# Wide products in runs, norm sums finished on GpSimd, and another order of work at latent attention's end

### Which function is being tuned?

```python
def rmsnorm(x, g):
    xf = x.astype(jnp.float32)
    y = xf * lax.rsqrt(jnp.mean(xf * xf, axis=-1, keepdims=True) + NORM_EPS)
    return (y * g.astype(jnp.float32)).astype(x.dtype)

def sqrelu_mlp(h, w1, w2):                      # first stack, 4 layers
    return jnp.square(jax.nn.relu(h @ w1)) @ w2

def swiglu(x, w13, w2):                         # second stack, 2 layers, twice in each
    gu = x @ w13
    gate, up = gu[..., :D_FF_2], gu[..., D_FF_2:]
    return (jax.nn.silu(gate) * up) @ w2
...
    y_mla = mla_branch(cq, ckv, kr, cos, sin, ...)   # causal softmax attention, 8 heads, then @ w_out
    g = jax.nn.sigmoid(gates.astype(jnp.float32)).astype(h.dtype)
    merged = g[..., :D_MODEL] * y_ssd + g[..., D_MODEL:] * y_mla
    h = h + merged @ w_o[l]
    h = h + 0.5 * swiglu(rms_norm(h, ln_ffn2[l]), ffn2_w13[l], ffn2_w2[l])
```

### What was edited?

Four things are put together. In `pe_wide` the sixteen products of one half strip no longer alternate: four 512-column products, then all eight of 256 columns, then the other four of 512; the spread of a norm's factor, where one is given, moves from after the fourth chunk to after the 256-column run. GpSimd adds all four pairs of squares and then the two halves to each other, and TensorE sums one chunk where it summed two of GpSimd's and two of ScalarE's. In latent attention the turn of the probabilities of step 2 comes ahead of the third gate product, and three banks of the attention's rows are turned inside the fourth gate product, the last inside the output product that follows. ScalarE's and VectorE's orders there are changed to match.

```diff
 def pe_wide(E, b0, s, between=None):
     n, a, b = pe_block(E, S, DC)
     for m in range(2):
-        c = slice(m * P, (m + 1) * P)
+        c, o = slice(m * P, (m + 1) * P), ps[:, b0 + m, :]
+
+        def both(ks):
+            for k in ks:
+                last = nc.tensor.matmul(o, a[:, k, c], ahl[:, k].rearrange("p a t -> p (a t)"), start=k == 0, stop=k == DC - 1)
+            return last
+        both(range(4))
         for k in range(DC):
-            last = mm2(ps[:, b0 + m, :], a[:, k, c], b[:, k, c], k, k == 0, k == DC - 1)
-            if between is not None and m == 0 and k == 3:
-                between()
+            nc.tensor.matmul(o[:, 0:S], b[:, k, c], ah[:, k], start=False, stop=False)
+        if between is not None and m == 0:
+            between()
+        last = both(range(4, DC))
         if m:
             ends(E, n, last, s)

-def pool_added(E, pairs):
-    for k in range(1, pairs):
+def pool_added(E):
+    for k in range(1, 4):
         E.eng.wait_ge(s_qd, E.next(s_qd, 1 if k > 1 else 2))
         if k > 1:
             E.eng.wait_ge(s_qa, E.sofar(s_qa))
-        op = nc.gpsimd.tensor_tensor(sqs, sqs if k > 1 else sq[:, 0:2, :], sq[:, 2 * k:2 * k + 2, :], ALU.add)
...
+        nc.gpsimd.tensor_tensor(sqs, sqs if k > 1 else sq[:, 0:2, :], sq[:, 2 * k:2 * k + 2, :], ALU.add).then_inc(s_qa, E.adds(s_qa))
+    E.eng.wait_ge(s_qa, E.sofar(s_qa))
+    nc.gpsimd.tensor_tensor(sqs[:, 0, :], sqs[:, 0, :], sqs[:, 1, :], ALU.add).then_inc(s_qr, E.adds(s_qr))

-def pe_added_sums(E, b, pairs):
+def pe_added_sums(E, b):
     E.eng.wait_ge(s_qr, E.next(s_qr))
-    for c in range(2):
-        for q in range(NT):
-            nc.tensor.matmul(ps[:, b, S + q:S + q + 1], sqs[:, c, q * P:(q + 1) * P], ones[:, 0:1], start=c == 0 and q == 0, stop=False)
-    for pair in range(pairs, 4):
-        E.eng.wait_ge(s_sq, E.next(s_sq))
-        for c in (2 * pair, 2 * pair + 1):
-            for q in range(NT):
-                last = nc.tensor.matmul(ps[:, b, S + q:S + q + 1], sq[:, c, q * P:(q + 1) * P], ones[:, 0:1], start=False, stop=c == 7 and q == 1)
+    for q in range(NT):
+        last = nc.tensor.matmul(ps[:, b, S + q:S + q + 1], sqs[:, 0, q * P:(q + 1) * P], ones[:, 0:1], start=q == 0, stop=q == 1)
     last.then_inc(s_ss, E.adds(s_ss))

 # TensorE, end of latent attention
-def gate(j):
+def gate(j, between=None):
     if j:
         E.eng.wait_ge(s_sg, sg + j)
-    pe_T(E, ah, al, 7, s_mm)
+    pe_T(E, ah, al, 7, s_mm, between=between)
...
 values(1)
+turn(2)
 gate(2)
-turn(2)
 values(2)
 turn(3)
-gate(3)
+
+def banks(m):
+    if m == 0:
+        E.eng.wait_ge(s_od, od + 3)
+        for b in range(3):
+            pe_turn_bank(E, b, orow)
+
+def last_bank(k):
+    if k == 2:
+        E.eng.wait_ge(s_od, od + 4)
+        pe_turn_bank(E, 3, orow)
+gate(3, banks)
 values(3)
-E.eng.wait_ge(s_od, od + 3)
-for b in range(3):
-    pe_turn_bank(E, b, orow)
...
-E.eng.wait_ge(s_od, E.sofar(s_od))
-pe_turn_bank(E, 3, orow)
-pe_pair(E, 4, s_md)
+pe_pair(E, 4, s_md, last_bank)

 # ScalarE, the same stretch
-def gate(b):
+def gate(b, turns=()):
     E.eng.wait_ge(s_mm, E.next(s_mm))
+    for t in turns:
+        turned(t)
     nc.scalar.activation(ge2[b][:, :, :], bank(7), ACT.Tanh, scale=0.5).then_inc(s_sg, E.adds(s_sg))
-    act_hi(E)
+    if not turns:
+        act_hi(E)
...
 exps(3)
+probs()
 gate(2)
 probs()
-probs()
-gate(3)
-for b in range(4):
-    turned(b)
-for _ in range(2):
+gate(3, range(3))
+turned(3)
+for _ in range(3):
     act_hi(E)

 # VectorE, the same stretch
 def turned(b):
     E.eng.wait_ge(s_uh, E.next(s_uh))
     for c in (2 * b, 2 * b + 1):
-        last = nc.vector.tensor_tensor(al[:, c, :], bank(b)[:, c % 2, :], ah[:, c, :].bitcast(F32), ALU.subtract)
-    last.then_inc(s_ol, E.adds(s_ol, 2))
+        nc.vector.tensor_tensor(al[:, c, :], bank(b)[:, c % 2, :], ah[:, c, :].bitcast(F32), ALU.subtract).then_inc(s_ol, E.adds(s_ol))
...
 out(2)
 dve_lo(E)
-dve_lo(E)
+for b in range(2):
+    turned(b)
 out(3)
-for b in range(4):
-    turned(b)
-for _ in range(2):
+turned(2)
+turned(3)
+for _ in range(3):
     dve_lo(E)
```

More of the change, by code:

```diff
@@ L456, in pe_freeing @@
             ends(E, n, last, s)
[L458 to L465, removed]
         def pe_wide(E, b0, s, between=None):
@@ L555, in pool_added @@
                     E.eng.wait_ge(s_qa, E.sofar(s_qa))
-                op = nc.gpsimd.tensor_tensor(sqs, sqs if k > 1 else sq[:, 0:2, :], sq[:, 2 * k:2 * k + 2, :], ALU.add)
[L557 to L560, removed]
-        def pe_added_sums(E, b, pairs):
-            E.eng.wait_ge(s_qr, E.next(s_qr))
-            for c in range(2):
-                for q in range(NT):
-                    nc.tensor.matmul(ps[:, b, S + q:S + q + 1], sqs[:, c, q * P:(q + 1) * P], ones[:, 0:1], start=c == 0 and q == 0, stop=False)
-            for pair in range(pairs, 4):
-                E.eng.wait_ge(s_sq, E.next(s_sq))
-                for c in (2 * pair, 2 * pair + 1):
-                    for q in range(NT):
-                        last = nc.tensor.matmul(ps[:, b, S + q:S + q + 1], sq[:, c, q * P:(q + 1) * P], ones[:, 0:1], start=False, stop=c == 7 and q == 1)
+                nc.gpsimd.tensor_tensor(sqs, sqs if k > 1 else sq[:, 0:2, :], sq[:, 2 * k:2 * k + 2, :], ALU.add).then_inc(s_qa, E.adds(s_qa))
+            E.eng.wait_ge(s_qa, E.sofar(s_qa))
+            nc.gpsimd.tensor_tensor(sqs[:, 0, :], sqs[:, 0, :], sqs[:, 1, :], ALU.add).then_inc(s_qr, E.adds(s_qr))
+        def pe_added_sums(E, b):
+            E.eng.wait_ge(s_qr, E.next(s_qr))
+            for q in range(NT):
+                last = nc.tensor.matmul(ps[:, b, S + q:S + q + 1], sqs[:, 0, q * P:(q + 1) * P], ones[:, 0:1], start=q == 0, stop=q == 1)
             last.then_inc(s_ss, E.adds(s_ss))
@@ L644, in act_scaled @@
                 if squares and c % 2:
-                    act_square(E, c // 2, xT[:, c - 1:c + 1, :], s_qd if c < 6 else s_sq)
+                    act_square(E, c // 2, xT[:, c - 1:c + 1, :], s_qd)
         def dve_scaled(E, gcol, c):
@@ L809, in pe_mlp @@
             pe_pair(E, 0, s_md, lambda k: pe_rows_later(E, k))
-            pe_added_sums(E, 7, 3)
+            pe_added_sums(E, 7)
             h(2, spread)
@@ L1541, in act_start @@
             for b in range(4):
-                act_square(E, b, xT[:, 2 * b:2 * b + 2, :], s_qd if b < 3 else s_sq)
+                act_square(E, b, xT[:, 2 * b:2 * b + 2, :], s_qd)
             act_hi(E)
@@ L1601, in pe_value_strip @@
         def pe_value_strip(E, b):
-            pe_added_sums(E, 3, 3)
+            pe_added_sums(E, 3)
             blk = pe_block(E, S, DC)
@@ L3263, in _ @@
             for layer in range(DEPTH):
-                pool_added(E, 3)
-                pool_added(E, 3)
+                pool_added(E)
+                pool_added(E)
             for _ in range(2 * DEPTH2):
-                pool_added(E, 3)
+                pool_added(E)
         @block.tensor
```

### Where does the old version spend its time?

How to read it: one execution, slowest core, us unless ns; L and a number is a source line. 1 busy time by engine, 2 the same in 40 slices (tenths; PEclk the granted TensorE clock), 3 DMA queues, 4 the chain that set the end, 5 groups by cost and what they waited for, 6 DMA issues and landing times.

```text
span 3055.7 us, 44834 instructions
## 1 busy us (share of the span) xinstructions
PE 2967.5 (97%) x18942; PEld 2663.0 (87%) x18942; DVE 2128.8 (70%) x2549; ACT 1517.6 (50%) x2040; POOL 39.8 (1%) x30
## 2 busy tenths in 40 slices
PE   9999998999999999999999999999999999999999
PEld 8888997888988899888988989989888898898988
DVE  5677776676657766676877876657778778764776
ACT  5543565434654355534544844545454466454543
POOL 0000000000000000000000000000000000000000
PEclk9999998999999999999999999999999999999999
DMA  7355451354444554355554534535546544352453
GB/s 233 125 166 196 143 177 56 126 196 165 153 138 165 194 169 139 111 197 187 184 196 154 167 127 138 152 104 180 185 165 199 179 152 141 126 165 97 164 195 110
DMA packets 381975, 482.47 MB, mean 158 GB/s; under 512 B 33009, under 2 KB 330143, under 8 KB 381776
## 3 DMA queue, kind: packets, MB, share of 16 engines
q1 hardware_dynamic: 380616, 477.22, 47.5%
q0 software_dynamic: 560, 2.13, 0.2%
q10 hardware_dynamic: 600, 0.27, 0.0%
HBM read 478.47 MB, written 1.08 MB: 157 GB/s over the span
## 4 chain that ended last, share of the span: by engine, by line
PE 85%; DVE 9%; ACT 5%; issue 2%; DMA 0%; DVEq 0%; ACTq 0%
PE ps L425 18%; PE ps L427 17%; PE ps L426 17%; PE ps L464 15%; PE ps L465 7%; DVE wl L408 3%; ACT wh L398 2%; PE ps L463 2%; PE ps L462 1%; PE ps L1377 1%; DVE ar L2689 0%; PE ps L1197 0%; DVE ar L1307 0%; PE ps L714 0%; DVE sm L1312 0%
## 5 line engine op out<-in xcount | busy, mean ns | idle before, releaser
L408 DVE TENSOR_TENSOR wl<-raw,wh 128x2048 fp32r<-128x2048 f32 x456 | 1038.4, 2282 | 424.9 <-ACT wh L398 424.8
L398 ACT ACTIVATE wh<-raw 128x2048 fp32r<-128x2048 f32 x456 | 863.1, 1901 | 479.4 <-PE ps L427 240.2
L464 PE MATMUL ps<-ahl,wh 128*128 128x512 f32 x1904 | 684.0, 398 | 0.0
L425 PE MATMUL ps<-ahl,wh 128*128 128x256 f32 x1928 | 564.5, 293 | 21.6 <-DVE ahl L653 8.7
L426 PE MATMUL ps<-ahl,wh 128*128 128x256 f32 x1928 | 555.0, 288 | 0.0
L427 PE MATMUL ps<-ahl,wl 128*128 128x256 f32 x1928 | 554.5, 288 | 0.0
L465 PE MATMUL ps<-ahl,wl 128*128 128x256 f32 x1904 | 534.7, 281 | 0.0
L464 PEld LDWEIGHTS ps<-ahl,wh 128*128 128x128 f32 x1904 | 358.6, 188 | 76.5
L425 PEld LDWEIGHTS ps<-ahl,wh 128*128 128x128 f32 x1928 | 379.2, 197 | 33.3 <-issue 21.3
L426 PEld LDWEIGHTS ps<-ahl,wh 128*128 128x128 f32 x1928 | 379.7, 197 | 0.3 <-issue 0.2
L427 PEld LDWEIGHTS ps<-ahl,wl 128*128 128x128 f32 x1928 | 379.0, 197 | 0.0
(11 more groups left out here) (409 smaller groups left out, 4087.0 us busy)
## 6 DMA issues: line engine op xcount, KB each, us to landing
raw<-in_ffn_w SPq DMA_DIRECT2D x264, 512.0 KB, 4.2
raw<-in_mlp_w SPq DMA_DIRECT2D x256, 512.0 KB, 4.3
raw<-in_w_in SPq DMA_DIRECT2D x124, 512.0 KB, 4.4
raw<-in_da_w_in SPq DMA_DIRECT2D x48, 512.0 KB, 5.3
raw<-in_ple_gate_w SPq DMA_DIRECT2D x32, 512.0 KB, 4.4
raw<-in_w_ssd_out SPq DMA_DIRECT2D x32, 512.0 KB, 4.3
raw<-in_fox_w_in SPq DMA_DIRECT2D x24, 512.0 KB, 4.6
raw<-in_nsa_w_in SPq DMA_DIRECT2D x20, 512.0 KB, 4.7
```

What stands on the lines that cost most here:

```text
L398: nc.scalar.activation(wh[:, slot, 0:sizes[n]], raw[:, slot, 0:sizes[n]], ACT.Copy).then_inc(s_hi, E.adds(s_hi))
L408: nc.vector.tensor_tensor(wl[:, slot, 0:sizes[n]], raw[:, slot, 0:sizes[n]], wh[:, slot, 0:sizes[n]].bitcast(F32), ALU.subtract).then_inc( ...
L425: nc.tensor.matmul(o, wa, xa, start=start, stop=False)
L464: nc.tensor.matmul(o, wa, both, start=start, stop=False)
```

### How long did it take before?

| | before |
|---|---|
| device time, median of 3 | 3057.65 us (3055.53 to 3057.67) |
| profiled execution: its own time / its span | 3057.54 us / 3055.7 us |
| TensorE busy (matmul) | 2967.5 us, 97% |
| VectorE busy | 2128.8 us, 70% |
| ScalarE busy | 1517.6 us, 50% |
| GpSimd busy | 39.8 us, 1% |
| granted TensorE clock, mean | 0.983 |

### Did it help?

Change in run time: -1.0%.

The changed kernel takes 3025.8 us (median, 3024.88 to 3027.83) against 3057.66 us before: ratio 0.9897, 95% interval 0.9885 to 0.9908, so 31.9 us less. The profiled execution spans 3024.2 us against 3055.7.

The account below looks back on a forecast made before the run. The prediction took TensorE, busy for 2967.5 of 3055.7 us, to bound the kernel. Its terms gave 3057.65 - 12 (wide products) - 15 (norms) - 12 (latent attention's end), about 3019 us, range 3009 to 3036.

Parts of the forecast that it names:

- Latent attention's end: End of latent attention, two layers: covering TensorE's waits of 2.53 and 2.98 us and the clock loss wins 12 us.
- Norms: Sums of twelve norms on TensorE: four records instead of 16, 1.7 us down to about 0.45, win 15 us.
- Wide products in runs: MLP half strips, 272 of them: like-width products in runs win some 0.045 us per half, 12 us.
- The slower side: Norms: GpSimd's longer chain stalls TensorE about 3 us each where adds take 2.6, ending near 3066 us; slower 0.03.

### Why was the prediction right in its sum and wrong in its terms?

The kernel before took 3057.66 us, the forecast was 3019 us (3009 to 3036), and the change measured 3025.8 us, ratio 0.9897 (0.9885 to 0.9908). The main cause of the 31.9 us is that TensorE, busy for 97% of the span before and after, no longer stands idle at latent attention's end: with the old order there put back alone, the kernel took 3042.71 us, 16.9 us more. Alternating the wide products again cost 9.3 us (3035.07 us), the old sums of the norms 4.9 us (3030.67 us). The three add up to 31.1 us; each is uncertain by some 5 us, so this shows no large effect of the parts on each other, and no more.

- *Latent attention's end, forecast 12 us, measured 13 to 17.* The mechanism was right: TensorE waited 2.53 us for the copy of turned probabilities and 2.98 us for the last normalised output, and in the changed trace the second wait is gone and 0.4 us at most is left of the first. In total the waits of these two lines fell from 12.5 to 1.4 us. From the kernel before to the changed one the two stretches past latent attention shrank by 17.4 us; with the old order put back alone they grew by 13.5 us. The forecast's size lies below both, because the clock loss was read in one layer only, and the sum then discounted: behind the second wait the granted clock was at its lower level, 1.2 GHz, for 3.4 us in that layer but for 6.8 us in the other, 5 us of time together, and after the change it was whole in both stretches. With the old order put back, one layer had no such stretch and was still 6.2 us longer, so 11 to 12 us of this term are waits and the rest is clock that varies.

- *Norms, forecast 15 us, measured about 5.* This is the step that failed. TensorE's part was sized rightly: 20.5 us of sums became 4.8. That all of it would reach the end was wrong, in two places. Ahead of the sums, TensorE now waits for GpSimd, 3.5 us more in all; the forecast had its adds done in time from one norm of an MLP, where they were, and did not look at the other norms. In three of them, two attention inputs and the first gated MLP, the third add took 5.54 us and not 1.29, and in the kernel's first norm two adds took over 3 us each.

  Behind the sums the chain of root, reciprocal, spread and rectified blocks had next to no slack: the first hidden block was ready 0.1 us before TensorE took it up, and 0.1 us also lies between the two where TensorE waits. With the old sums the stretch to the second matrix took 6.12 us without a wait, with the new ones 6.84 and a wait of 0.56 us. The four gated MLPs lost 0.2 to 0.8 us each on the same chain at the spread. With the old sums put back alone, the 3.5 us ahead and 6.6 us behind were gone.

  The two traces show why the chain could not move up with the sums: ScalarE takes the root behind a high part of a weight block, so that in the MLP the root starts 0.58 us earlier against the start of the sums where TensorE is done 1.33 us earlier, and in a gated MLP, with a table load in between, no earlier at all (2.71 us after the start of the sums, before and after). No run moved that high part, so this link is read and not tested. That a change of VectorE's queue order frees the MLPs is shown. Two runs moved a low part of 2.3 us on VectorE, and issued the spread in the gated MLPs later, both with the new sums: with the low part behind the first hidden block, the stretch was 6.12 us again and the kernel took 3020.31 us; with it only behind the spread factor's copy, 8.16 us and 3032.13 us.

- *Wide products in runs, forecast 12 us, measured about 7, and some 2 more from the later spread.* The direction was right. The forecast set the price of a half strip in runs from the spacings in long runs of one width, 2.77 us, and took 0.045 us as won; its own numbers (2.82 less 2.77, less 0.01 for two changes of width) give 0.04, or 11 us. A half strip fell from 2.820 to 2.793 us, 0.027, because the 512-column products between two runs of 256 columns start 0.230 us apart on average and not 0.227 as in a long run; why they do stays open. On 272 halves 0.027 us are 7 us. With the products in turn again the spread of a norm's factor stands earlier in TensorE's stream, and the stretches behind the sums took 2.7 us more.

- *The slower side.* The forecast named GpSimd's longer chain on TensorE's path as the likeliest way to be slower, at about 3 us a norm where an add takes 2.6 us. By its own rows the price is 0.7 us: an add of 2.6 and half a one of 1.3 behind the last square at 167.88 end at 171.8, and the sums' place was 171.11. The chain did come on the path, but only in four of twelve norms, with 1.8 us at most; the forecast's price for it was far too high, and its place in the main sum, none, too low.

The errors of the terms (1 to 5 us too little, 10 and 3 to 5 too much) cancel in part; the sum came out within 7 us for that reason, not because each step was right. That is luck in the number, and a sound mechanism in two of the three terms.

### What carries over to other kernels?

Work taken off the busiest engine is worth its time only as far as the chain beside it has slack at that place; read the distance between the chain's last result and the engine's first use of it (here next to nothing) before crediting the whole saving, and look for a link that will not move up with the saving (here a root behind other work in ScalarE's queue). When unrelated work sits in an in-order queue on such a chain, move it behind the last link, not one link down: here the one made the stretch 6.12 us, the other 8.16, from 6.84. A helper engine's time must be read at each place where it runs, with what the other engines do there, and a clock loss at each place where the wait occurs.

### What did the runs show of the hardware that was not expected?

An add of GpSimd on 128 by 512 float32 took 1.29 us on its own and 5.54 us where VectorE had started the first of two differences of two SBUF operands 0.1 us before (378.02 to 382.50). It ended 1.16 us after both were over, close to its time alone, so it got almost nowhere while they ran, and did not get in between them. Three norms showed the same 5.54 us. The Trainium skill, "SBUF — State Buffer", section "Who interferes with whom", states that a VectorE instruction with two SBUF inputs contends with a GpSimd instruction that reads SBUF; this trace agrees, by the 5.54 us. It goes the other way too: a difference on VectorE that started at 171.36 us, during GpSimd's last add in an MLP's norm, took 2.50 us and not 2.29 as before the change.

Alternating products of 512 and 256 columns cost about 0.352 us a pair, against 0.227 and 0.119 us in long runs of one width: some 6 ns a pair for the mixing, of which the runs of four and eight win back about half.
